# The mixers' Fourier transform over 512 tokens, factored into a step over token tiles and products over 128 tokens

## The chip, the cores and the metric
The kernel runs on one core of a Trainium2 chip. The metric is the device time of one execution in microseconds: the median of three runs before is 3320.66 us (3316.99 to 3329.31). Lower is better.

## The reference, cut to what matters
The program is a block of two layers (feed-forward, mixer, feed-forward) followed by a second block (sparse attention, mixture of experts, gated recurrence, mixture of experts). Only the mixers are touched. A mixer projects the normed tokens h (512 tokens x 1024) to 2048 columns: 256 for pooling (a), 256 for the Fourier mixer (f), and queries, keys and values. The Fourier mixer is:

```python
def fourier_mixer(f, fourier_w):
    B, S, _ = f.shape
    f4 = f.reshape(B, S, N_FOURIER_GROUPS, FOURIER_GROUP_DIM).astype(jnp.float32)
    y = jnp.real(jnp.fft.fft2(f4, axes=(1, 3), norm='ortho'))
    y = y.astype(f.dtype).reshape(B, S, FOURIER_WIDTH)
    return y @ fourier_w
```

With C and S the cosine and sine matrices over the 512 tokens, and chan the product of the 64-point channel transform with fourier_w, this is y = C f chan_cos + S f chan_sin.

## The kernel before, in words
Stages run one after another, each in a scope with a barrier at its end; a mixer stage follows the first feed-forward stage of each layer, so there are two (mixer_0, mixer_1). TensorE works through a list of output banks, numbered in order; bank number o lies in one of the 8 PSUM banks, o mod 8. `banks.open` makes TensorE wait until the bank 8 places earlier has been copied out; `banks.take` makes a copying engine wait for the matmuls. Even banks are copied by ScalarE, odd ones by VectorE (`evacuate`, lines 660 and 662), each in its own program order.

A mixer in order: the normed tokens are turned; four groups of weights project them, banks 0 to 3 (tokens x 512 columns: a and f, the tile `af`), 4 to 7 (queries), 8 to 11 (keys), 12 to 15 (values). Banks 16 and 17 hold the pooling windows (lines 974 to 981, weights "near"). Banks 18 and 19 hold chan (line 988). Banks 20 to 23 hold the token transform (line 996): for the cosine and the sine part and for each half of the 256 columns of f, four matmuls over the four token tiles with 512 columns of the DFT matrix. Their copies make the tile `timed` (in the profile: mixer_xn, whose bytes it uses). Banks 24 and 25 hold the pooling product (line 1003), banks 26 and 27 the product of `timed` with chan (line 1011), which waits for the copies of banks 22 and 23. Banks 24 to 27 are split by `take_y_high` on ScalarE (line 930) and `take_y_low` on VectorE (line 936) into a high and a low part. Then comes attention over 16 units of head and query tile (lines 1028 to 1048), and the output projection (banks 32 to 39).

The projections run as three products of numbers split into a high and a low part: ScalarE makes the high part of each weight half (`split_high`, line 780) and VectorE the low part (`split_low`, line 787), two halves ahead of TensorE's use. The matmuls of lines 974 to 1011 take fp32 operands as they are, and the profile shows each as two records. Weights come through three raw buffers (`mixer_w_raw`): load i goes to buffer i mod 3 and is issued by the sync engine (SP, line 766) once load i - 3 is no longer needed. In order the loads are 0 to 7 (weight halves of the four projection groups), 8 and 9 (near), 10 and 11 (the DFT matrix, cosine and sine, 1 MB each), 12 to 15 (weight halves 8 to 11 for the output projection), 16 (the next stage's first weights). So load 11 waits for bank 16, load 12 for bank 17, load 13 for the cosine banks. In ScalarE's and VectorE's order, split 8 stands after the copies of banks 16 to 19 and ahead of those of banks 20 to 23, and split 9 after these:

```python
            evacuate(banks, act, 0, outputs, 16, 20)
            weights.split_high(act, 8, None)
            evacuate(banks, act, 0, outputs, 20, 24)
            weights.split_high(act, 9, 16)
            take_y_high(act, 0, 4)
```

GpSimd has no work in the mixers.

Of the kernel before, what the change touches and what calls it, by code (L numbers as in the profile page):

```python
# [836 lines left out]
def mixer(chip, name, layer, lam_init, next_chunk):  # L837
# [5 lines left out]
    with Scope(nc, name) as s:  # L843
# [9 lines left out]
            loads += halves(dram["mix_w"][layer, g])  # L853
        NEAR, DFT = len(loads), len(loads) + 2
        loads += [(dram["mix_near"][a], 17 + a) for a in range(2)]
        loads += halves(dram["mix_dft"], (22, 24))
        for g in range(4, 6):
            loads += halves(dram["mix_w"][layer, g])
        loads.append((next_chunk, None))
# [18 lines left out]
        mix = [s.sb(f"mixed{i}", [P, SEQ]) for i in range(2)]  # L878
        mixT = [s.sb(f"mixedT{i}", [P, TT, P]) for i in range(2)]
        o_tok = s.sb("o_tok", [P, TT, HEADS, P])  # L880
        lam = s.sb("lam", [P, 8])
        lam_prod = s.sb("lam_prod", [P, 2, 64])
        head_gain = s.sb("head_gain", [P, HEADS])
# [21 lines left out]
        for a in range(2):  # L905
            outputs[16 + a] = [piece(pooled[:, a, :])]
            outputs[18 + a] = [piece(chan[:, a, :])]
            outputs[20 + a] = [piece(timed[:, a, :])]
            outputs[22 + a] = [piece(timed[:, 2 + a, :])]
        Y = 24  # L910
        HEAD_T = 28
        OUT = 32
# [8 lines left out]
        def head_root(act, part):  # L921

            act.wait_ge(head_var, part + 1)
            act.activation(head_stat(3, part), head_stat(2, part), ACT.Sqrt).then_inc(head_rstd, 1)

        def take_y_high(act, first, last):

# [30 lines left out]
        def _(pe):  # L958
# [26 lines left out]
            for part in range(2):  # L985
# [2 lines left out]
                    last = pe.matmul(bank[:, 256 * a:256 * a + 256], chan_dft[:, part, :], four_w[:, a, :],  # L988
                                     start=True, stop=True)
                last.then_inc(banks.computed, 1)  # L990
            for part in range(2):
                dft = weights.get(pe, DFT + part)[:, :].rearrange("p (s t) -> p s t", s=TT)
                for a in range(2):
                    bank = banks.open(pe, 20 + 2 * part + a)
                    for t in range(TT):
                        last = pe.matmul(bank[:, :], af[:, t, 256 + P * a:256 + P * a + P], dft[:, t, :],
                                         start=(t == 0), stop=(t == TT - 1))
                    last.then_inc(banks.computed, 1)
            banks.wait_for(pe, 16)
            banks.wait_for(pe, 17)  # L1000
            for a in range(2):
# [61 lines left out]
                pass  # L1063
            weights.project(pe, 5, OUT + 4, y_high, y_low, True)

        @block.scalar
        def _(act):
            norm.scalar_stats(act)
# [10 lines left out]
                    act.activation(lam[:, 2:4], lam[:, 0:2], ACT.Exp).then_inc(lam_exps, 1)  # L1079
            evacuate(banks, act, 0, outputs, 16, 20)  # L1080
            weights.split_high(act, 8, None)
            evacuate(banks, act, 0, outputs, 20, 24)
            weights.split_high(act, 9, 16)
            take_y_high(act, 0, 4)
            for step in range(U + 3):
# [34 lines left out]
        def _(dve):  # L1120
# [18 lines left out]
                    own(dve.tensor_scalar(head_gain[:, :], chip.gain("attn_head_norm", layer), 1.0 - lam_init, None, ALU.mult))  # L1139
            evacuate(banks, dve, 1, outputs, 16, 20)  # L1140
            weights.split_low(dve, 8)
            evacuate(banks, dve, 1, outputs, 20, 24)
            weights.split_low(dve, 9)
            take_y_low(dve, 0, 4)
            dve.wait_ge(alibi_loaded, 16)
# [1979 lines left out]
def constants():  # L3125

    import numpy as np
    t = np.arange(SEQ)
    near = np.zeros((4, SEQ, SEQ))
    for g, w in enumerate((2, 4, 8, 16)):  # L3130
        lo, hi = np.maximum(t - w // 2, 0), np.minimum(t + w - w // 2, SEQ)
        inside = (t[:, None] >= lo[None, :]) & (t[:, None] < hi[None, :])
        near[g] = inside / (hi - lo)[None, :] - np.eye(SEQ)
    wide = np.pad(near, ((0, 0), (0, 0), (NEIGHBOURS, NEIGHBOURS)))
    near = np.stack([wide[:, P * k:P * k + P, P * k:P * k + REACH] for k in range(TT)], 2)
    near = near.reshape(2, 2, P, TT, REACH).transpose(0, 2, 1, 3, 4).reshape(2, P, 2 * TT * REACH)
    turn = 2 * np.pi * (np.outer(t, t) % SEQ) / SEQ
    dft = np.stack([np.cos(turn), np.sin(turn)]) / math.sqrt(SEQ)
    dft = dft.reshape(2, TT, P, SEQ).transpose(2, 0, 1, 3).reshape(P, 4096)
    c = np.arange(64)  # L3140
    turn = 2 * np.pi * (np.outer(c, c) % 64) / 64
    chan = np.zeros((P, 2, P))
    for i in range(2):
        chan[64 * i:64 * i + 64, 0, 64 * i:64 * i + 64] = np.cos(turn) / 8
        chan[64 * i:64 * i + 64, 1, 64 * i:64 * i + 64] = -np.sin(turn) / 8
    gap = np.abs(np.arange(P)[:, None] + 384 - np.arange(STRIP)[None, :])
    slopes = 2.0 ** (-8.0 * (np.arange(HEADS) + 1) / HEADS)
    alibi = -slopes[None, :, None] * gap[:, None, :] * 8
    at = np.arange(P)
    masks = np.zeros((P, len(LEVELS), P), np.int32)  # L3150
    masks[:, 0] = np.eye(P)
    for l, b in enumerate(LEVELS[1:]):
        same = at[:, None] // (2 * b) == at[None, :] // (2 * b)
        masks[:, l + 1] = same & (at[:, None] // b % 2 == 0) & (at[None, :] // b % 2 == 1)
    keep = np.broadcast_to((np.arange(SEQ) % P != 0).astype(np.float32), (P, SEQ))
    moe = np.zeros((P, 512))
    moe[:, 0:P] = at[:, None] < at[None, :]
    moe[:, P:2 * P] = at
    moe[:, 296:296 + TT] = at[:, None] + P * np.arange(TT)
    moe[:, 256:272], moe[:, 272:288], moe[:, 288:288 + NOV] = P * np.arange(NE), np.arange(NE), np.arange(NOV)  # L3160
    f = np.float32
    return {"moe_const": moe.astype(f), "hgrn_masks": masks, "hgrn_keep": keep, "nsa_buckets": np.concatenate([distance_buckets(), distance_buckets()[:, ::-1]], 1), "mix_near": near.astype(f), "mix_dft": dft.astype(f), "chan_dft": chan.astype(f), "alibi": alibi.astype(f)}
# [110 lines left out]
```

## Time and profile before

| what | value |
|---|---|
| median of three runs | 3320.66 us (3316.99 to 3329.31) |
| the profiled execution, device time | 3326.29 us |
| its span, first to last instruction | 3324.4 us |
| mean granted TensorE clock | 0.981 |
| TensorE busy | 3204.6 us (96%) |
| VectorE, ScalarE, GpSimd busy | 2050.0, 1435.8, 319.5 us |
| mixer 0, mixer 1 | about 391 to 605 us, about 1366 to 1581 us |

Times of rows count from the start of the span. PE is TensorE's matmuls, PEld its weight loads, DVE is VectorE, ACT is ScalarE, POOL is GpSimd, SP the sync engine that issues the loads. In a timeline row the columns are start, duration, engine, line, operation, output and inputs, shapes and count; a bracket tells how long the engine sat idle before it and what ended that. A row with a count merges records that follow one another; its duration is from the first start to the last end.

### The profile page before, as it was taken

How to read it: one execution, taken by the hardware profiler on the slowest of the kernel's cores; microseconds unless marked ns; L12 is line 12 of the kernel's file. 1: busy time of each engine (PE TensorE's matmuls, PEld its weight loads, DVE VectorE, ACT ScalarE, POOL GpSimd, SP SyncE). 2: the span in 40 equal slices, each digit the busy share in tenths (PEclk: the TensorE clock that was granted, in tenths of full speed). 3: DMA queues.
4: the chain of work that ended last, by engine and by line, in shares of the span. 5: the costliest groups of instructions: out<-in, count | busy, mean ns of one | idle time of the engine just before them, and what ended most of it. 6: DMA issues, size and time to landing. Idle time of an engine off the chain costs nothing. (4 is left out here: it accounts for less than half of the span.)

```text
span 3324.4 us, 40625 instructions
## 1 busy us (share of the span) xinstructions
PE 3204.6 (96%) x15644; PEld 2575.3 (77%) x15644; DVE 2050.0 (62%) x2698; ACT 1435.8 (43%) x1938; POOL 319.5 (10%) x233
## 2 busy tenths in 40 slices
PE   7999999999999999999999989899999989999998
PEld 6888786788878888767788878556788778877887
DVE  5454427455445554436555554664899868868997
ACT  4222225322223222325322232473688647646885
POOL 0000000000000000000000000251143400002434
PEclk9999999999989999999999989899999999999999
DMA  5332221333223332232433223300999931219998
GB/s 197 146 151 95 100 90 52 133 152 133 114 82 146 152 134 93 106 141 33 171 149 140 109 80 129 83 1 26 375 414 412 307 101 61 64 44 382 413 414 301
DMA packets 99992, 534.18 MB, mean 161 GB/s; under 512 B 22000, under 2 KB 22896, under 8 KB 51456
## 3 DMA queue, kind: packets, MB, share of 16 engines
q1 hardware_dynamic: 89472, 494.37, 39.3%
q0 software_dynamic: 6624, 24.12, 2.6%
q10 hardware_dynamic: 3744, 13.63, 1.0%
q8 instruction: 99, 1.62, 0.2%
q14 instruction: 53, 0.43, 0.0%
HBM read 511.02 MB, written 31.02 MB: 163 GB/s over the span
## 5 line engine op out<-in xcount | busy, mean ns | idle before, releaser
L454 ACT ACTIVATE ffn_silu_gate<-ffn_gate_up 128x512 f32<-128x512 f32 x88 | 52.6, 598 | 937.4 <-PE ffn_gate_up L117 937.4
L516 DVE TENSOR_TENSOR ffn_product<-ffn_silu_gate,ffn_gate_up 128x512 f32<-128x512 f32 x88 | 60.5, 688 | 542.4 <-ACT ffn_silu_gate L454 542.4
L2890 DVE TENSOR_TENSOR moe_low<-moe_raw,moe_high 128x2048 fp32r<-128x2048 f32 x144 | 344.6, 2412 | 19.4 <-ACT moe_high L2758 18.8
L115 PE MATMUL ffn_down<-ffn_down_high,ffn_hid_high 128*128 128x512 f32 x704 | 278.8, 396 | 3.1 <-DVE x_tok L540 3.1
L2758 ACT ACTIVATE moe_high<-moe_raw 128x2048 fp32r<-128x2048 f32 x144 | 274.2, 1917 | 12.4 <-PE moe_bank L117 10.3
L540 DVE SCALAR_TENSOR_TENSOR x_tok<-ffn_down,x_tok 128x512 f32<-128x512 f32 x352 | 231.6, 685 | 75.3 <-PE ffn_down L117 71.9
L116 PE MATMUL ffn_down<-ffn_down_low,ffn_hid_high 128*128 128x512 f32 x704 | 277.5, 394 | 0.0
L117 PE MATMUL ffn_down<-ffn_down_high,ffn_hid_low 128*128 128x512 f32 x704 | 277.1, 394 | 0.0
L115 PE MATMUL ffn_gate_up<-ffn_h_high,w 128*128 128x512 f32 x704 | 276.6, 393 | 0.0
L116 PE MATMUL ffn_gate_up<-ffn_h_low,w 128*128 128x512 f32 x704 | 274.4, 390 | 0.0
L117 PE MATMUL ffn_gate_up<-ffn_h_high,w 128*128 128x512 f32 x704 | 274.2, 389 | 0.0
L115 PE MATMUL ffn_gate_up<-ffn_h_high,ffn_gate_up_high 128*128 128x512 f32 x704 | 273.9, 389 | 0.0
L116 PE MATMUL ffn_gate_up<-ffn_h_low,ffn_gate_up_high 128*128 128x512 f32 x704 | 273.9, 389 | 0.0
L117 PE MATMUL ffn_gate_up<-ffn_h_high,ffn_gate_up_low 128*128 128x512 f32 x704 | 273.9, 389 | 0.0
L1370 POOL MEMSET nsa_k_tok<- 128x1984 f32 x1 | 1.8, 1751 | 2111.5 <-PE nsa_bank L1457 2111.5
L115 PEld LDWEIGHTS ffn_down<-ffn_down_high,ffn_hid_high 128*128 128x128 f32 x704 | 134.7, 191 | 32.5 <-DVE x_tok L540 4.4
L117 PEld LDWEIGHTS ffn_down<-ffn_down_high,ffn_hid_low 128*128 128x128 f32 x704 | 134.3, 191 | 28.5
L116 PEld LDWEIGHTS ffn_down<-ffn_down_low,ffn_hid_high 128*128 128x128 f32 x704 | 134.6, 191 | 28.1
L115 PE MATMUL moe_bank<-moe_high,moe_xT_high 128*128 128x512 f32 x384 | 154.4, 402 | 0.0
L117 PEld LDWEIGHTS ffn_gate_up<-ffn_h_high,w 128*128 128x128 f32 x704 | 132.4, 188 | 27.7
L116 PEld LDWEIGHTS ffn_gate_up<-ffn_h_low,w 128*128 128x128 f32 x704 | 132.7, 189 | 26.7
L117 PEld LDWEIGHTS ffn_gate_up<-ffn_h_high,ffn_gate_up_low 128*128 128x128 f32 x704 | 132.1, 188 | 27.5
(640 smaller groups left out, 7365.1 us busy)
## 6 DMA issues: line engine op xcount, KB each, us to landing
moe_raw<-in_moe_w SPq DMA_DIRECT2D x192, 1024.0 KB, 8.6
ffn_raw_gate_up<-in_ffn_gate_up SPq DMA_DIRECT2D x85, 1024.0 KB, 6.0
ffn_ada_w<-in_ada_w SPq DMA_DIRECT2D x32, 1536.0 KB, 7.0
ffn_raw_down<-in_ffn_down SPq DMA_DIRECT2D x88, 512.0 KB, 3.4
mixer_w_raw<-in_mix_w SPq DMA_DIRECT2D x22, 1024.0 KB, 5.2
hgrn_w_raw<-in_hgrn_w SPq DMA_DIRECT2D x19, 1024.0 KB, 5.1
nsa_w_raw<-in_nsa_w SPq DMA_DIRECT2D x13, 1024.0 KB, 6.2
moe_y<-moe_y ACTq DMA_DIRECT2D x26, 512.0 KB, 8.0
```

Of the source, the lines that this page charges most:

```text
L115: pe.matmul(out, lhsT[0], rhs[0], start=first, stop=False)
L116: pe.matmul(out, lhsT[0], rhs[1], start=False, stop=False)
L117: return pe.matmul(out, lhsT[1], rhs[0], start=False, stop=last)
L454: act.activation(silu_gate[slot][:, :], gate_up_ps[2 * slot][:, :], ACT.Silu).then_inc(silu_done, 1)
L516: dve.tensor_tensor(product[slot][:, :], silu_gate[slot][:, :], gate_up_ps[2 * slot + 1][:, :], ALU.mult)\
L540: dve.scalar_tensor_tensor(out=xs, in0=down_ps[o % 4][:, :], scalar=0.5, in1=xs, op0=ALU.mult, op1=ALU.add).then_inc(x_added, 1)
L1370: pool.memset(cmp_bias, MASKED).then_inc(bias_filled, 1)
L2758: act.activation(high[n % SPLITS][:, :, :], raw[n % RAWS][:, :, :], ACT.Copy).then_inc(high_ready, 1)
L2890: dve.tensor_tensor(low[n % SPLITS][:, :, :], raw[n % RAWS][:, :, :], high[n % SPLITS][:, :, :].bitcast(FP32), ALU.subtract)\
```

## The change: what it does
Write the output frequency as k = 4m + r (r from 0 to 3, m from 0 to 127) and the token as n = 128 t + p. The sum over the token tile t has only the factors 1, -1, i and -i, and depends on r alone. So a step over the four tiles of f, by additions and subtractions, makes four combinations: the sum of all four tiles, the sum of the even tiles less that of the odd ones, and the differences of tiles 0 and 2 and of 1 and 3. These run on GpSimd, in four instructions, into buffers that attention uses later (`sc[1]`, `ex[0]`). What is left is, for each class r, a product over the 128 tokens of a tile with a 128 x 256 matrix (128 cosines, 128 sines); r = 1 and 3 take two such products each, of the two differences. A mixer's 16 matmuls of 512 columns become 12 of 256 columns. The DFT constants become 12 matrices of 128 x 128 (128 x 1536, 0.75 MB) in one load in place of two loads of 1 MB, and the loads behind it move up one place.

Banks 20 to 23 now hold, for each half of f's columns, r = 0 and 2 (even bank, ScalarE) and r = 1 and 3 (odd bank, VectorE). Each is copied in two instructions of 256 elements, which write every fourth element of a row of `timed`. TensorE waits once for GpSimd's third counted instruction before the transform. Lines 1003, 1011 and all after them are unchanged.

```diff
--- before.py
+++ after.py
@@ -853,7 +853,7 @@
             loads += halves(dram["mix_w"][layer, g])
         NEAR, DFT = len(loads), len(loads) + 2
         loads += [(dram["mix_near"][a], 17 + a) for a in range(2)]
-        loads += halves(dram["mix_dft"], (22, 24))
+        loads.append((dram["mix_dft"], 24))
         for g in range(4, 6):
             loads += halves(dram["mix_w"][layer, g])
         loads.append((next_chunk, None))
@@ -878,6 +878,9 @@
         mix = [s.sb(f"mixed{i}", [P, SEQ]) for i in range(2)]
         mixT = [s.sb(f"mixedT{i}", [P, TT, P]) for i in range(2)]
         o_tok = s.sb("o_tok", [P, TT, HEADS, P])
+        folds = sc[1][:, :, :].rearrange("p a t -> p (a t)").rearrange("p (f c) -> p f c", f=4)
+        even_odd = ex[0][:, 0, :].rearrange("p (f c) -> p f c", f=2)
+        summed, folded = s.sem("summed"), s.sem("folded")
         lam = s.sb("lam", [P, 8])
         lam_prod = s.sb("lam_prod", [P, 2, 64])
         head_gain = s.sb("head_gain", [P, HEADS])
@@ -905,8 +908,6 @@
         for a in range(2):
             outputs[16 + a] = [piece(pooled[:, a, :])]
             outputs[18 + a] = [piece(chan[:, a, :])]
-            outputs[20 + a] = [piece(timed[:, a, :])]
-            outputs[22 + a] = [piece(timed[:, 2 + a, :])]
         Y = 24
         HEAD_T = 28
         OUT = 32
@@ -922,6 +923,16 @@
 
             act.wait_ge(head_var, part + 1)
             act.activation(head_stat(3, part), head_stat(2, part), ACT.Sqrt).then_inc(head_rstd, 1)
+
+        def take_timed(eng, a, odd):
+
+            bank = banks.take(eng, 20 + 2 * a + odd)
+            dst = timed.rearrange("p (c a) (m r) -> p c a m r", c=2, r=4)[:, :, a, :, :]
+            src = bank[:, :].rearrange("p (r c m) -> p r c m", r=2, c=2)
+            for r in range(2):
+                at = dst[:, :, :, odd + 2 * r]
+                ins = eng.tensor_copy(at, src[:, r, :, :]) if odd else eng.activation(at, src[:, r, :, :], ACT.Copy)
+            ins.then_inc(banks.evacuated[odd], 1)
 
         def take_y_high(act, first, last):
 
@@ -988,14 +999,19 @@
                     last = pe.matmul(bank[:, 256 * a:256 * a + 256], chan_dft[:, part, :], four_w[:, a, :],
                                      start=True, stop=True)
                 last.then_inc(banks.computed, 1)
-            for part in range(2):
-                dft = weights.get(pe, DFT + part)[:, :].rearrange("p (s t) -> p s t", s=TT)
-                for a in range(2):
-                    bank = banks.open(pe, 20 + 2 * part + a)
-                    for t in range(TT):
-                        last = pe.matmul(bank[:, :], af[:, t, 256 + P * a:256 + P * a + P], dft[:, t, :],
-                                         start=(t == 0), stop=(t == TT - 1))
-                    last.then_inc(banks.computed, 1)
+            dft = weights.get(pe, DFT)[:, 0:6 * 256].rearrange("p (f n) -> p f n", f=6)
+            pe.wait_ge(folded, 3)
+            for a in range(2):
+                sums, others, evens, odds = [folds[:, f, P * a:P * a + P] for f in range(4)]
+                bank = banks.open(pe, 20 + 2 * a)
+                pe.matmul(bank[:, 0:256], sums, dft[:, 0, :], start=True, stop=True)
+                pe.matmul(bank[:, 256:512], others, dft[:, 1, :], start=True, stop=True).then_inc(banks.computed, 1)
+                bank = banks.open(pe, 21 + 2 * a)
+                for r in range(2):
+                    at = bank[:, 256 * r:256 * r + 256]
+                    pe.matmul(at, evens, dft[:, 2 + 2 * r, :], start=True, stop=False)
+                    last = pe.matmul(at, odds, dft[:, 3 + 2 * r, :], start=False, stop=True)
+                last.then_inc(banks.computed, 1)
             banks.wait_for(pe, 16)
             banks.wait_for(pe, 17)
             for a in range(2):
@@ -1063,6 +1079,17 @@
                 pass
             weights.project(pe, 5, OUT + 4, y_high, y_low, True)
 
+        @block.gpsimd
+        def _(pool):
+            for t in range(TT):
+                banks.wait_for(pool, t)
+            first, second = af[:, 0:2, 256:512], af[:, 2:4, 256:512]
+            pool.tensor_tensor(even_odd, first, second, ALU.add).then_inc(summed, 1)
+            pool.tensor_tensor(folds[:, 2:4, :], first, second, ALU.subtract).then_inc(folded, 1)
+            pool.wait_ge(summed, 1)
+            pool.tensor_tensor(folds[:, 0, :], even_odd[:, 0, :], even_odd[:, 1, :], ALU.add).then_inc(folded, 1)
+            pool.tensor_tensor(folds[:, 1, :], even_odd[:, 0, :], even_odd[:, 1, :], ALU.subtract).then_inc(folded, 1)
+
         @block.scalar
         def _(act):
             norm.scalar_stats(act)
@@ -1079,7 +1106,8 @@
                     act.activation(lam[:, 2:4], lam[:, 0:2], ACT.Exp).then_inc(lam_exps, 1)
             evacuate(banks, act, 0, outputs, 16, 20)
             weights.split_high(act, 8, None)
-            evacuate(banks, act, 0, outputs, 20, 24)
+            for a in range(2):
+                take_timed(act, a, 0)
             weights.split_high(act, 9, 16)
             take_y_high(act, 0, 4)
             for step in range(U + 3):
@@ -1139,7 +1167,8 @@
                     own(dve.tensor_scalar(head_gain[:, :], chip.gain("attn_head_norm", layer), 1.0 - lam_init, None, ALU.mult))
             evacuate(banks, dve, 1, outputs, 16, 20)
             weights.split_low(dve, 8)
-            evacuate(banks, dve, 1, outputs, 20, 24)
+            for a in range(2):
+                take_timed(dve, a, 1)
             weights.split_low(dve, 9)
             take_y_low(dve, 0, 4)
             dve.wait_ge(alibi_loaded, 16)
@@ -3134,9 +3163,11 @@
     wide = np.pad(near, ((0, 0), (0, 0), (NEIGHBOURS, NEIGHBOURS)))
     near = np.stack([wide[:, P * k:P * k + P, P * k:P * k + REACH] for k in range(TT)], 2)
     near = near.reshape(2, 2, P, TT, REACH).transpose(0, 2, 1, 3, 4).reshape(2, P, 2 * TT * REACH)
-    turn = 2 * np.pi * (np.outer(t, t) % SEQ) / SEQ
-    dft = np.stack([np.cos(turn), np.sin(turn)]) / math.sqrt(SEQ)
-    dft = dft.reshape(2, TT, P, SEQ).transpose(2, 0, 1, 3).reshape(P, 4096)
+    def waves(r):
+        turn = 2 * np.pi * (np.outer(np.arange(P), 4 * np.arange(P) + r) % SEQ) / SEQ
+        return np.cos(turn) / math.sqrt(SEQ), np.sin(turn) / math.sqrt(SEQ)
+    (cos0, sin0), (cos1, sin1), (cos2, sin2), (cos3, sin3) = [waves(r) for r in range(4)]
+    dft = np.concatenate([cos0, sin0, cos2, sin2, cos1, sin1, -sin1, cos1, cos3, sin3, sin3, -cos3], 1)
     c = np.arange(64)
     turn = 2 * np.pi * (np.outer(c, c) % 64) / 64
     chan = np.zeros((P, 2, P))
```

## Rows read from the trace of the kernel before
**Rows 1.** The page, part 1: busy time of an engine, share, instructions.
```profile
PE 3204.6 (96%) x15644; PEld 2575.3 (77%) x15644; DVE 2050.0 (62%) x2698; ACT 1435.8 (43%) x1938; POOL 319.5 (10%) x233
```

**Rows 2.** Busy time by stretch (stretch, length, engines, granted clock, DMA share, GB/s).
```profile
491.60:505.20 13.60, 13.60 (x34) 6.13 (x34) 3.58 (x3) 4.41 (x5) 0.00 (x0) 1.00 0.53 190
...
603.70:608.60 4.90, 0.40 (x3) 0.01 (x1) 2.82 (x7) 0.96 (x3) 0.00 (x0) 1.00 0.30 89
608.60:611.00 2.40, 2.26 (x10) 1.89 (x11) 2.08 (x6) 1.51 (x4) 0.00 (x0) 0.64 1.05 435
```

**Rows 3.** Timeline of TensorE, mixer 0, 490 to 515 us.
```profile
490.03 1.99 PE L988 MATMUL mixer_bank<-mixer_small,mixer_chan_dft 128*128 128x256 f32 x8
491.87 13.90 PE L996 MATMUL mixer_bank<-mixer_w_raw,mixer_af 128*128 128x512 f32 x32
505.60 1.88 PE L1003 MATMUL mixer_bank<-mixer_xn,mixer_small 128*128 128x512 f32 x4
507.31 7.03 PE L1011 MATMUL mixer_bank<-mixer_xn 128*128 128x512 f32 x16
```

**Rows 4.** Timeline of the other engines, mixer 0, 488 to 506 us.
```profile
488.57 0.33 SPq L766 DMA_DIRECT2D mixer_w_raw<-in_mix_dft  x1
...
490.14 16.45 SPq L766 DMA_DIRECT2D mixer_w_raw<-in_mix_w  x4
...
497.11 1.91 ACT L780 ACTIVATE w<-mixer_w_raw 128x2048 fp32r<-128x2048 f32 x1 [5.31 <-DMA mixer_w_raw<-in_mix_w]
...
499.06 2.29 DVE L787 TENSOR_TENSOR w<-mixer_w_raw,w 128x2048 fp32r<-128x2048 f32 x1 [6.30 <-ACT w L780]
...
501.26 0.68 DVE L662 COPY mixer_xn<-mixer_bank 128x512 f32<-128x512 f32 x1
```

**Rows 5.** Issue to landing (us, last): at 488.57, 490.14 and 1464.16.
```profile
mixer_w_raw<-in_mix_dft SPq DMA_DIRECT2D x1, 1024.0 KB, 4.9
...
mixer_w_raw<-in_mix_w SPq DMA_DIRECT2D x1, 1024.0 KB, 6.9
...
mixer_w_raw<-in_mix_dft SPq DMA_DIRECT2D x1, 1024.0 KB, 5.1
```

**Rows 6.** Timeline of mixer 1, 1464 to 1490 us.
```profile
1464.16 0.33 SPq L766 DMA_DIRECT2D mixer_w_raw<-in_mix_dft  x1
...
1467.46 13.90 PE L996 MATMUL mixer_bank<-mixer_w_raw,mixer_af 128*128 128x512 f32 x32
...
1482.91 7.03 PE L1011 MATMUL mixer_bank<-mixer_xn 128*128 128x512 f32 x16
```

**Rows 7.** Groups of instructions by line and shape: busy us, mean ns | idle before.
```profile
L1738 DVE COPY nsa_probsT<-nsa_bank 128x256 f32<-128x256 f32 x8 | 3.4, 424 | 1.8 <-PE nsa_bank L1495 1.8
...
L1689 DVE COPY nsa_k_tok<-nsa_cmp_rows 128x248 f32<-128x248 f32 x2 | 0.7, 371 | 0.1
...
L1597 ACT ACTIVATE nsa_probsT<-nsa_bank 128x256 f32<-128x256 f32 x8 | 3.1, 383 | 17.2 <-PE nsa_bank L1495 17.2
```

**Rows 8.** Timeline of VectorE in the sparse attention: two copies in a row.
```profile
2075.47 1.28 DVE L662 COPY nsa_k_tok<-nsa_bank 128x512 f32<-128x512 f32 x2
```

**Rows 9.** Groups of instructions of GpSimd by line and shape.
```profile
L2852 POOL TENSOR_SCALAR moe_first_pick<-moe_const,moe_place,moe_member 128x128 f32<-128x128 f32 x16 | 53.1, 3324 | 0.0
...
L1339 POOL TENSOR_TENSOR nsa_q_tok<-nsa_q_tok,nsa_cmp_fac 128x496 f32<-128x496 f32 x2 | 2.9, 1480 | 2.8 <-DVE nsa_cmp_fac L1710 2.8
```

**Rows 10.** Timeline of mixer 0's projections, 421 to 433 us.
```profile
421.61 0.69 DVE L662 COPY mixer_af<-mixer_bank 128x512 f32<-128x512 f32 x1 [4.75 <-PE mixer_bank L117]
423.63 2.29 DVE L787 TENSOR_TENSOR mixer_w_low<-mixer_w_raw,mixer_w_high 128x2048 fp32r<-128x2048 f32 x1 [1.32 <-ACT mixer_w_high L780]
...
432.75 0.39 PE L117 MATMUL mixer_bank<-mixer_h_high,mixer_w_low 128*128 128x512 f32 x1
```

## Prediction

> **What bounds the kernel now.** I read the shares of the engines first: TensorE is busy 96% of the 3324.4 us span, GpSimd 10% [rows 1]. So the end moves only by what TensorE gets back, and a stage must be read for what TensorE waits for in it. In the busy time by stretch, TensorE is busy for all 13.60 us of mixer 0's Fourier transform over the tokens, at granted clock 1.00 (2.4 GHz), while DMA takes half of what it could [rows 2]. The timeline shows the same: 32 records of line 996 without a gap, then lines 1003 and 1011, none with a wait [rows 3]. Each of the 16 fp32 matmuls of a mixer is two records. From the first of line 996 to the first of line 1003 it is 505.60 - 491.87 = 13.73 us, 0.429 us a record. ScalarE and VectorE have time to spare there [rows 4]. So these 13.73 us, twice in the program, are on the path, and what is saved stays saved if nothing else is late.
>
> **The change, part by part.**
>
> *Matmuls.* 16 of 512 columns become 12 of 256 columns: 32 records become 24. The trace has this form: line 988 runs 8 records of 128x256 from 490.03 until line 996 begins at 491.87, 0.23 us a record [rows 3]. Half of the 512-column record would be 0.215. So 24 records take 5.52 us (5.15 at the least), and TensorE gives back 13.73 - 5.52 = 8.21 us per mixer. With nothing late, line 1003 would begin at 491.87 + 5.52 = 497.39, and line 1011, 1.71 us later [rows 3], at 499.10 instead of 507.31.
>
> *What is late next.* Line 1011 waits for all four transform banks to be copied out. Ahead of those copies, in the program order of ScalarE and VectorE, stands the split of the next weight half (split 8), which waits for its load. Before, that load was issued at 490.14 and landed 6.9 us later [rows 4, 5], ScalarE began at 497.11, and the copies came after it. If that stayed, the saving would halve. But the change also takes one of the two DFT loads out, so the half of weights moves up into its place in SP's queue: the issue at 488.57, which waits for the first near bank and landed in 4.9 us although the next load followed 1.57 us behind [rows 4, 5]. That neighbour stays, so I take 4.9: landing at 493.47. Mixer 0 then goes:
> ScalarE begins 0.07 us after landing, as before (497.04 to 497.11), at 493.54, and takes 1.91: 495.45. VectorE begins 0.04 later (497.11 + 1.91 = 499.02 to 499.06): 495.49. Its next copy begins 2.20 after (499.06 to 501.26): 497.69 [rows 4].
> VectorE now has four copies of 128x256 instead of two of 128x512. Rows of that form take 0.424 us, on ScalarE 0.383 [rows 7]. Two copies in a row of 0.682 take 1.28 [rows 8], so one begins 0.08 before the other's end, and four end at 497.69 + 3 x 0.34 + 0.42 = 499.13. With a handover of 0.05, line 1011 begins at 499.18, just behind TensorE's own 499.10. ScalarE's four end near 497.1, or a little after bank 22's matmuls, and decide nothing.
> Saved in mixer 0: 507.31 - 499.18 = 8.13 us. In mixer 1 the place in the queue is issued at 1464.16 and landed in 5.1 [rows 5, 6]; the same steps give 1464.16 + 5.1 + 0.07 + 1.91 + 0.04 + 2.20 + 1.44 + 0.05 = 1474.97, against TensorE's own 1467.46 + 7.23 = 1474.69, and against 1482.91 before [rows 6]: 7.94 us.
>
> *The strided copies.* They write every fourth element, 16 bytes apart, in place of a contiguous row; no row has such a write. The low end is the contiguous form (0.424 us); the high end is that 256 spread elements cost what 512 contiguous ones do (0.69, the copy at 501.26 [rows 4]), 0.27 more for each of four: 1.07 us per mixer. The nearest row is a VectorE copy of 128x248 that reads elements 64 bytes apart, in 0.371 us [rows 7], no dearer than contiguous ones, so I take the low end.
> The Trainium skill (Advanced Engine Details and Errata, Memory Cachelines) says that SBUF has lines of 16 bytes and that accesses that go to a new line each time pay a penalty. Every write here would. The row contradicts it for reads; no run here shows it for writes.
>
> *GpSimd.* Four two-input operations a mixer, of 512, 512, 256 and 256 elements, wait for the fourth bank of the first projection, copied out at 421.61 + 0.69 = 422.30 [rows 10]. A two-input row of 496 elements takes 1.48 us; the dearest elementwise row of GpSimd is 3.32 [rows 9]. So 4 to 13 us, done by 436. TensorE asks for the result at 491.8: 55 us of cover at the least. GpSimd has nothing else in the mixer, and the two buffers written are first used by attention. Cost: nothing; without cover it would be the 4 to 13 us.
> GpSimd's reads fall beside VectorE's split at 423.63, which has two SBUF inputs. TensorE uses that split's result from 432.75, and it was done at 425.92 [rows 10]. The Trainium skill (SBUF — State Buffer, Who interferes with whom) has such pairs block one another. That would push the split by the length of one GpSimd operation, and 6.8 us of slack takes even 3.32, so the sum is the same by either.
>
> *The rest.* Each mixer loads 0.75 MB of DFT instead of 2 MB; DMA is not what TensorE waits for here. The later loads keep their order and come earlier. The second split (9) loads as before at 490.14 and lands at 497.04, ScalarE is free then; VectorE's split 9 and the first two y copies end near 503, 3 us before attention, at about 499.2 + 6.9 = 506.1, asks for them. Attention and what follows keep their inner waits and move as a block. The wait that TensorE gains (for GpSimd) has only the transform queued behind it. It is met.
>
> *Sum.* 8.13 + 7.94 = 16.1 us off the profiled execution (3324.4 us of span, 3326.29 of device time, 5.6 or 0.17% above the median of 3320.66, so the saving carries over as it is): 3320.66 - 16.1 = 3304.6, in round numbers 3305.
>
> **The rivals.**
> *Spread writes are dear.* VectorE's copies at 0.69 make line 1011 1.07 us later per mixer: 13.9 us saved, 3307. For it: no row shows that such writes are free. Against it: the row of spread reads [rows 7]. It is what the rule of the Trainium skill on memory lines would give.
> *The load gains nothing.* It lands when it did (497.04), because the transfer is held up by something that the queue does not show: the whole chain is 3.57 us later in mixer 0, 3.4 in mixer 1, and 9.1 us are saved, 3312. For it: before, that very transfer took 6.9 us. Against: it was second in the queue then, and the first took 4.9. If the first place took 6.9, it would be 2 us per mixer, 3309. TensorE would stand 3.5 us at line 1011; after 4.9 us of near idleness at a stage's end its granted clock was 0.64 over the next 2.4 us [rows 2], about 0.9 us more a mixer.
> *More than reckoned.* 256-column records at 0.215 and copies that overlap better than two in a row: TensorE alone then gives 8.58 us a mixer, 17.2 in all, 3303.5.
> *Slower.* GpSimd becomes the bound: TensorE stands at its new wait until the fourth operation ends. It costs from 69 us after 422.3 on, one for one, and the kernel is slower than before from 77 us on, some 19 us an operation: at 100 us line 1011 is at 422.3 + 100 + 7.2 = 529.5, 22 us late in each mixer: 3365. For it: GpSimd's 3.32 us for 128 elements shows that its price is not by size. Against: that is a sixth of 19.
>
> **How the numbers follow.** The forecast (3305) has 0.74, of its own between 3302 and 3308; dear writes 0.11; the load that gains little or nothing 0.08; more than reckoned 0.05; slower 0.02. About 0.5%, or 16.6 us, is what a measurement can tell here (the three runs of before lie 12 us apart): the limit is 3304.1, just under the forecast. Two in five of the forecast's chance (0.30) lie beyond it, with nearly all of the better case (0.04) and a little of the dear writes (0.02): 0.36. Slower, with a stray reading, 0.03; within, the rest, 0.61. The range takes in the rivals of less saving, and the scatter of a median of few runs (some 4 us) on both sides: 3299 to 3313.
>
> **What would show it.** Right: 24 records of 128x256 at about 0.23 us in place of line 996's 32; line 1011 begins 7.3 us after the transform's first record, where it was 15.4; the weight load before split 8 issued with the first near bank and landed in about 5 us; GpSimd's four operations over before 440 us; the granted clock 1.00 throughout. Wrong: VectorE copies of 128x256 well over 0.42 us; ScalarE's split 8 beginning later than 2 us after the transform's first record; a TensorE wait ended by GpSimd; or attention, which I moved as a block, taking longer than before.

## The result and the profile after

The changed kernel takes 3316.03 us (median of 18 runs, 3308.7 to 3321.9); the kernel before, in 18 runs beside it, 3326.13 us (3316.99 to 3341.02). The ratio is 0.9970, 95% interval [0.9960, 0.9979]: faster by 7 to 13 us, and 11 us above the forecast of 3305. Comparisons of the same kernel in two later experiments gave 0.9969 [0.9957, 0.9981] and 0.9963 [0.9949, 0.9977].

The profiled execution of the changed kernel has a span of 3319.5 us (before: 3324.4). Its shares of the engines, to be held against [rows 1] (busy us, share, instructions):

```profile
PE 3193.8 (96%) x15628; PEld 2576.0 (78%) x15628; DVE 2053.8 (62%) x2702; ACT 1437.1 (43%) x1942; POOL 334.2 (10%) x241
```

TensorE has 10.8 us less work and 16 matmul records fewer; GpSimd has 14.7 us more in eight instructions. This says little: whether TensorE used the time is seen only in the mixer. Timeline of TensorE there, against [rows 3] (start, length, then what; in brackets the idle time ahead of it):

```profile
494.70 0.59 PE L1007 MATMUL mixer_bank<-mixer_w_raw,mixer_scores 128*128 128x256 f32 x2
...
499.45 0.59 PE L1013 MATMUL mixer_bank<-mixer_w_raw,mixer_scores 128*128 128x256 f32 x2
499.88 1.88 PE L1019 MATMUL mixer_bank<-mixer_xn,mixer_small 128*128 128x512 f32 x4
502.83 7.10 PE L1027 MATMUL mixer_bank<-mixer_xn 128*128 128x512 f32 x16 [1.07 <-issue]
...
1457.56 0.59 PE L1007 MATMUL mixer_bank<-mixer_w_raw,mixer_scores 128*128 128x256 f32 x2
...
1465.60 7.11 PE L1027 MATMUL mixer_bank<-mixer_xn 128*128 128x512 f32 x16 [0.98 <-issue]
```

Line numbers have moved: the transform is now lines 1007 to 1013, and the two products (1003 and 1011 before) are 1019 and 1027. The transform's 24 records last 499.88 - 494.70 = 5.18 us, 0.216 each, where 32 took 13.73. The second product begins 8.13 us after the transform's first record, where it was 15.44; in mixer 1 8.04, where it was 15.45. So 7.31 + 7.41 = 14.7 us are gained there, and a new wait of about 1 us stands ahead of the product. What that wait is for is in the timelines of SyncE, ScalarE and VectorE, against [rows 4]:

```profile
491.41 9.67 SPq L766 DMA_DIRECT2D mixer_w_raw<-in_mix_w  x4
...
496.49 1.91 ACT L780 ACTIVATE w<-mixer_w_raw 128x2048 fp32r<-128x2048 f32 x1 [1.85 <-DMA mixer_w_raw<-in_mix_w]
498.31 2.06 ACT L934 ACTIVATE mixer_xn<-mixer_bank 128x256 f32<-128x256 f32 x4
...
498.43 2.29 DVE L787 TENSOR_TENSOR w<-mixer_w_raw,w 128x2048 fp32r<-128x2048 f32 x1 [2.83 <-ACT w L780]
500.64 2.09 DVE L934 COPY mixer_xn<-mixer_bank 128x256 f32<-128x256 f32 x4
```

The chain is the one that the prediction drew: load, ScalarE's split, VectorE's split, VectorE's four copies, product. The copies end at 502.73, and line 1027 begins at 502.83. They took 2.09 us where 1.44 had been put. The load was issued 3.29 us ahead of the transform, as the first load was before, and took (issue to landing, against [rows 5]):

```profile
mixer_w_raw<-in_mix_w SPq DMA_DIRECT2D x1, 1024.0 KB, 5.1
```

The granted clock is 1.00 throughout (busy time by stretch, columns as in [rows 2]):

```profile
494.70:502.80 8.10, 7.06 (x29) 5.13 (x27) 5.06 (x7) 6.31 (x8) 0.00 (x0) 1.00 0.66 233
502.80:510.00 7.20, 7.17 (x18) 3.09 (x20) 4.10 (x4) 1.13 (x3) 0.00 (x0) 1.00 1.01 377
```

GpSimd's new work ends 63 us before TensorE asks for it, but its second operation and one of VectorE's were slowed (timelines of GpSimd and VectorE, mixer 0):

```profile
425.32 1.30 POOL L1087 TENSOR_TENSOR mixer_exps<-mixer_af 128x512 f32<-128x512 f32 x1 [423.72 <-DVE mixer_af L662]
426.58 3.34 POOL L1088 TENSOR_TENSOR mixer_scores<-mixer_af 128x512 f32<-128x512 f32 x1
429.88 0.79 POOL L1090 TENSOR_TENSOR mixer_scores<-mixer_exps 128x256 f32<-128x256 f32 x1
430.62 0.73 POOL L1091 TENSOR_TENSOR mixer_scores<-mixer_exps 128x256 f32<-128x256 f32 x1
...
426.47 2.30 DVE L787 TENSOR_TENSOR mixer_w_low<-mixer_w_raw,mixer_w_high 128x2048 fp32r<-128x2048 f32 x1 [1.32 <-ACT mixer_w_high L780]
428.69 1.37 DVE L1161 TENSOR_TENSOR mixer_lam_prod<-mixer_small 128x128 f32<-128x128 f32 x1
```

### The profile page after: what moved, and what is told of

It reads as the page before. It is cut to its first block and busy times, and to the rows that moved or that the text cites. A ratio compares the mean times of both kernels' runs of the same rounds, so it can differ in the third digit from the quotient of the medians.

```text
span 3319.5 us, 40609 instructions
## 1 busy us (share of the span) xinstructions
PE 3193.8 (96%) x15628; PEld 2576.0 (78%) x15628; DVE 2053.8 (62%) x2702; ACT 1437.1 (43%) x1942; POOL 334.2 (10%) x241
## 5 line engine op out<-in xcount | busy, mean ns | idle before, releaser
L116 PEld LDWEIGHTS ffn_gate_up<-ffn_h_low,ffn_gate_up_high 128*128 128x128 f32 x704 | 132.1, 188 | 27.6
```

Source lines behind the costliest of these rows:

```text
L116: pe.matmul(out, lhsT[0], rhs[1], start=False, stop=False)
```

## The experiments

The question left by the profile is a sum: the mixers give 14.7 us, the medians show 10.1. Theory A: what the mixers give reaches the end one for one, and the difference is scatter. Theory B: a part is given back after the mixers. Each "+" below is the time from the transform's first record to the second product's first, in mixer 0 and mixer 1; "after it" is the time from that product to the next stage's first normalisation row (98.8 us in the first profile of before). The ratio, with its 95% interval, is to runs of the kernel before made beside that run; r1 to r4, r5 to r8, r9 to r11, r12 to r14, and r15 with r16 share one set of these each. It can differ by some us from what the medians give.

| run | the edit to the changed kernel | + (us) | after it (us) | median (us) | ratio to before |
|---|---|---|---|---|---|
| r1 | none | 8.15, 8.21 | 99.3, 98.8 | 3311.58 | 0.9969 [0.9957, 0.9981] |
| r2 | transform four times | 22.44, 22.44 | 99.1, 99.7 | 3342.3 | 1.0062 [1.0050, 1.0074] |
| r3 | copies ahead of split 8 | 6.90, 6.89 | 99.1, 98.7 | 3313.16 | 0.9973 [0.9962, 0.9984] |
| r4 | a second load put back | 11.89, 11.76 | 101.0, 100.5 | 3327.14 | 1.0010 [1.0001, 1.0018] |
| r5 | contiguous copies | 7.50, 7.35 | 99.2, 99.9 | 3314.16 | 0.9960 [0.9944, 0.9976] |
| r6 | GpSimd's work eight times | 8.14, 8.17 | 99.6, 102.3 | 3318.7 | 0.9978 [0.9964, 0.9992] |
| r7 | r3, and one copy for two | 6.90, 6.90 | 98.8, 103.6 | 3313.61 | 0.9968 [0.9956, 0.9981] |
| r8 | r7, and products at stage starts | 6.90, 6.89 | 98.8, 98.8 | 3301.42 | 0.9925 [0.9909, 0.9942] |
| r9 | late modulation stores | 8.15, 8.19 | 99.2, 98.8 | 3315.5 | 0.9978 [0.9967, 0.9989] |
| r10 | r8 and r9 | 6.90, 6.90 | 98.8, 98.7 | 3305.72 | 0.9946 [0.9931, 0.9961] |
| r12 | before, with r8's products | 15.45, 15.45 | 98.8, 98.7 | 3322.44 | 0.9998 [0.9987, 1.0009] |
| r15 | none | 8.14, 8.19 | 99.2, 98.8 | 3312.36 | 0.9963 [0.9949, 0.9977] |
| r16 | r8's products alone | 8.11, 8.17 | 99.3, 101.2 | 3310.35 | 0.9953 [0.9936, 0.9971] |

**The same kernel again, and four times the transform.** r1 changes nothing. r2:

```diff
-                pe.matmul(bank[:, 0:256], sums, dft[:, 0, :], start=True, stop=True)
-                pe.matmul(bank[:, 256:512], others, dft[:, 1, :], start=True, stop=True).then_inc(banks.computed, 1)
+                for again in range(4):
+                    pe.matmul(bank[:, 0:256], sums, dft[:, 0, :], start=True, stop=True)
+                    last = pe.matmul(bank[:, 256:512], others, dft[:, 1, :], start=True, stop=True)
+                last.then_inc(banks.computed, 1)
...
-                for r in range(2):
+                for r in (0, 1) * 4:
```

> The changed kernel as it is, beside the others of this series on one chip. Two theories. One: what the mixers save (line 1027 begins 8.1 us after the transform's first record where it was 15.4, 14.7 us in all) arrives at the end whole, and the 10 us of the first comparison are scatter: 14 to 15 us below the kernel before, give or take that scatter. Two: about a third is given back behind the transform, by a TensorE clock that falls in later stages: 10 us again.

> The changed kernel with the 12 matmuls of the transform run four times over (the same values). 96 records at 0.216 us are 20.7 us, then line 1019's 1.7, so line 1027 begins 22.4 us after the first record instead of 8.1. Theory one (the mixers' time reaches the end one for one): 28.7 us above the changed kernel of this series, 14 above the kernel before. Theory two (a third lost on the way): about 20 above the changed kernel.

TensorE of r2, mixer 0:

```profile
496.76 0.59 PE L1008 MATMUL mixer_bank<-mixer_w_raw,mixer_scores 128*128 128x256 f32 x2
...
519.20 7.03 PE L1029 MATMUL mixer_bank<-mixer_xn 128*128 128x512 f32 x16
```

The product came 14.3 us later in each mixer than in r1, 28.5 in all, and the median 30.7 later. So time put into the transform reaches the end whole; nothing downstream takes up a third of it. But against before, r2 is slower by 18.3 us by medians and 20.6 by the ratio, where its window is 14.0 longer. r1's own gain is 12.4 by medians and 10.3 by the ratio, so it does not decide between A and B.

**The copies.** r5 leaves the output's token order out, so that each copy writes contiguous runs of 128 elements:

```diff
-            dst = timed.rearrange("p (c a) (m r) -> p c a m r", c=2, r=4)[:, :, a, :, :]
+            dst = timed.rearrange("p (c a) (r m) -> p c a m r", c=2, r=4)[:, :, a, :, :]
```

> The changed kernel with the copies of banks 20 to 23 written contiguously instead of to every fourth element; this leaves out the ordering of the output tokens of the transform. If spread writes are dear, VectorE's four copies, 2.09 us now, take 1.44 (rows of the contiguous form: 0.42 each), and line 1027 begins 7.4 us after the transform's first record instead of 8.1: 1.3 us in all. If the copies are long for another reason (two engines at once, the source in PSUM), they stay at 2.09 and nothing moves.

Timelines of ScalarE, VectorE and TensorE of r5, mixer 0 (the last row is the product's first four records, where the view ends):

```profile
500.75 1.19 ACT L934 ACTIVATE mixer_xn<-mixer_bank 128x256 f32<-128x256 f32 x4
...
503.09 1.41 DVE L934 COPY mixer_xn<-mixer_bank 128x256 f32<-128x256 f32 x4
...
504.60 1.96 PE L1027 MATMUL mixer_bank<-mixer_xn 128*128 128x512 f32 x4 [0.44 <-issue]
```

Four contiguous copies take 1.41 us on VectorE, against 2.09, and 1.19 on ScalarE, against 2.06. The 1.44 of the prediction was the price of contiguous writes to 0.03 us; the spread ones cost 0.68 us more. The product moves by about as much: from 8.15 to 7.50 in mixer 0, from 8.21 to 7.35 in mixer 1.

**The copies taken off the path.** r3 puts ScalarE's and VectorE's split 8 behind the copies; r7 does that and copies a bank in one instruction of 512 elements instead of two of 256:

```diff
-            weights.split_high(act, 8, None)
...
+            weights.split_high(act, 8, None)
...
-            weights.split_low(dve, 8)
...
+            weights.split_low(dve, 8)
```

```diff
-            for r in range(2):
-                at = dst[:, :, :, odd + 2 * r]
-                ins = eng.tensor_copy(at, src[:, r, :, :]) if odd else eng.activation(at, src[:, r, :, :], ACT.Copy)
+            at = dst[:, :, :, odd::2].rearrange("p c m r -> p r c m")
+            ins = eng.tensor_copy(at, src) if odd else eng.activation(at, src, ACT.Copy)
```

> The changed kernel with the copies of banks 20 to 23 moved ahead of split 8 on ScalarE and VectorE. If the load and the split ahead of the copies are what line 1027 waits for, TensorE becomes the bound: line 1027 begins 6.9 us after the transform's first record (5.2 and 1.7), 1.1 earlier per mixer, 2.3 us in all. If the copies themselves are the bound, it begins after bank 23's last matmul and two copies, no earlier than 7.2.

> Copies ahead of split 8, as in the run before of that kind, and one instruction of 512 elements a bank instead of two of 256. Line 1027 begins 6.9 us after the transform's first record, as there, since TensorE is the bound. By the window it is 2.4 us below the changed kernel; the end showed nothing of that in the run before, so within scatter of it.

TensorE of r3, mixer 0:

```profile
498.48 1.88 PE L1019 MATMUL mixer_bank<-mixer_xn,mixer_small 128*128 128x512 f32 x4
500.20 7.03 PE L1027 MATMUL mixer_bank<-mixer_xn 128*128 128x512 f32 x16
```

The wait is gone, and the product stands at +6.90, TensorE's own time (5.18 + 1.72). The window gives 2.5 us more than the changed kernel's. The medians (3313.2, 3313.6) show none of it: 2.5 us is below what these comparisons resolve.

**The load.** r4 loads a second megabyte where the change took a load out, and TensorE waits for it as before:

```diff
+        loads.append((dram["mix_w"][layer, 4, :, 0:2048], 24))
...
+                if a == 1:
+                    weights.get(pe, DFT + 1)
```

> The changed kernel with a second load of 1 MB (of data that nothing reads) behind the DFT load, so that the weight half of split 8 stands again where it stood before the change, behind the near bank 17. If its place in the queue set the gain, split 8 begins 5.2 us after the transform's first record instead of 1.8, line 1027 at about 11.5 instead of 8.1, and the time rises by 6.9 us. If the place does not matter, nothing moves.

ScalarE and TensorE of r4, mixer 0, and its busy time by stretch (columns as in [rows 2]):

```profile
499.86 1.91 ACT L780 ACTIVATE w<-mixer_w_raw 128x2048 fp32r<-128x2048 f32 x1 [5.72 <-DMA mixer_w_raw<-in_mix_w]
...
506.10 8.80 PE L1030 MATMUL mixer_bank<-mixer_xn 128*128 128x512 f32 x16 [4.83 <-issue]
```

```profile
499.40:506.10 6.70, 1.87 (x5) 0.59 (x4) 4.20 (x5) 5.14 (x6) 0.00 (x0) 1.00 0.84 297
506.10:508.00 1.90, 1.90 (x3) 0.91 (x4) 1.28 (x1) 1.74 (x3) 0.00 (x0) 0.64 0.97 379
508.00:510.00 2.00, 2.00 (x4) 0.69 (x3) 2.00 (x3) 0.00 (x0) 0.00 (x0) 0.50 0.58 221
510.00:512.00 2.00, 2.00 (x6) 0.97 (x5) 0.34 (x1) 0.49 (x1) 0.00 (x0) 0.99 0.77 254
```

ScalarE's split 8 begins 5.65 us after the transform's first record, not 1.79: the earlier split does come from the removed load. TensorE then stands 4.83 us, and behind that wait its granted clock falls to 0.64 and 0.50 (1.2 GHz): the product's 16 records take 8.80 us instead of 7.10. The two mixers are 10.9 us longer than r1's, the median 15.6; I had expected about 7. The changed kernel's wait of 1 us leaves the clock at 1.00, one of 4.83 does not.

**GpSimd.** r6 does the four operations eight times over:

```diff
-            pe.wait_ge(folded, 3)
+            pe.wait_ge(folded, 24)
...
+            for again in range(8):
+                if again > 0:
+                    pool.wait_ge(folded, 3 * again)
...
```

> The changed kernel with GpSimd's four operations run eight times over (the same values); TensorE waits for the last. Eight times 6 us from about 425 end near 475, before the transform at 494. If GpSimd is hidden, line 1027 begins 8.1 us after the transform's first record and the time is that of the changed kernel. If its accesses slow VectorE's splits enough to hold TensorE, the projections get longer, by up to some us a mixer.

Its product stands at +8.14 and +8.17, as without the seven rounds: GpSimd is hidden even at eight times the work (the ratio's interval overlaps that of the first comparison). It met more of VectorE's splits (GpSimd and VectorE of r6, mixer 0; 0.74 and 2.29 alone):

```profile
441.03 2.78 POOL L1093 TENSOR_TENSOR mixer_scores<-mixer_exps 128x256 f32<-128x256 f32 x1
...
440.41 2.80 DVE L787 TENSOR_TENSOR w<-mixer_w_raw,w 128x2048 fp32r<-128x2048 f32 x1 [6.96 <-ACT w L780]
```

**The stall in mixer 1's attention.** "After it" is 100 to 104 us in mixer 1 of several changed kernels: late in attention all engines stand for some us at one place. I took this for the missing gain, on the theory that instructions come late because SyncE's small modulation stores begin then. r9 holds these stores (and in mixer 1 the store of zeros that goes with them) until attention's last value product, r10 adds that to r8, and r11, r13 and r14 are single executions of the kernel before.

```diff
+            sp.wait_ge(values_done, U)
```

> The changed kernel; SyncE issues the small-packet modulation stores of a mixer (line 288) only when all of attention's value products are done, instead of early in attention. Theory (an instruction fetch late behind those small packets makes mixer 1's attention stand still): from the product's first record to the next stage is about 98.8 us in mixer 1 as it was before the change, instead of 99.3 to 103.6, and the median falls by about 2 us, to 3314 (3311 to 3316). Rival (the stall has nothing to do with the stores): the stall shows again in the profile at the same place, or the time is that of the changed kernel, 3316. A second rival: the stores, now issued later, hold up the loads of the next stage behind them on SyncE, and the stage after the mixer begins 1 to 3 us later in both mixers: 3318 to 3322.

> The kernel before, one look. If the stall late in mixer 1's attention belongs to the changed kernel, then product to next stage is 98.8 us in both mixers here as in the first profile of before, and the mixers last 214.4 and 214.8 us. If it comes and goes in every kernel, mixer 1 may show 99.5 to 103 us here.

> The copies ahead of the split, one copy fewer, ten short identity products at the start of each normalisation stage (as in r8_awake), and the late stores of r9_late_stores. If the late stores take the stall out: 3299 (3296 to 3302), 2 us under r8_awake's 3301.4. If they do nothing: 3301. If they hold up later loads: 3303 to 3307.

r9's mixer 1 shows no stall (98.8), nor does r10's, but the medians are not lower: 3315.5 and 3305.72. (The second lies where I had put stores that hold up later loads; r9's does not.) And the kernel before has the stall: its four profiles give 98.8, 100.8, 103.8 and 99.3 us. TensorE in the third (r13), mixer 1:

```profile
1518.29 0.66 PE L1038 MATMUL mixer_bank<-ident,mixer_mixed 128*128 128x128 f32 x4 [1.03 <-issue]
...
1523.37 0.66 PE L1038 MATMUL mixer_bank<-ident,mixer_mixed 128*128 128x128 f32 x4 [2.23 <-DVE mixer_mixed L1167]
```

So this theory fell: the stall comes and goes in both kernels and can't be what the change gives back. Its cause stays open; r15 has early stores and no stall either.

**The rest of the program.** r13 and r14 also ask for the length of the stages outside the mixers.

> The kernel before, one look, for the length of its stages. If the changed kernel is longer outside the mixers, then the stages other than the mixers sum here to about 2875 us, 5 less than the 2879.6 us that they have in the mean over nine changed kernels; if not, to about 2880, as in the two profiles of before so far (2879.7 and 2880.4).

> As r13_before_third: 2875 us outside the mixers if the change costs something elsewhere, 2880 if not.

They sum to 2879.7, 2880.4, 2874.6 and 2877.0 us in four profiles of before, and to 2886.8, 2874.6, 2882.1 and 2874.8 in four with the changed mixers (after, r1, r9, r15). One kernel's own profiles lie up to 12 us apart; the means, 2877.9 and 2879.6, differ by less than that can tell. r13 gave the 2875 that I had put for a cost elsewhere, r14 a value between the two. The two mixers together last 429.2, 431.9, 434.1 and 430.3 us before, and 417.0, 415.4, 416.0 and 415.5 after: 15.4 us less in the mean, the window's 14.7 and the stall's luck.

**The low clock at the stage starts.** A normalisation stage leaves TensorE nearly idle at its start. r8 gives it ten short identity products there:

```diff
+        for _ in range(10):
+            pe.matmul(self.banks[0][:, 0:P], self.chip.ident[:, :], self.chip.ident[:, :], start=True, stop=True)
```

> The same with ten short matmuls by the identity, whose result nothing reads, at the start of each of the eight stages that begin with a norm, while TensorE waits for it. Theory one: the stretches of half clock that follow the idle time at these stage starts are lost time, and their number, which differs from run to run, is the scatter in which the transform's last few us drown. Then the low stretches at these starts go or get shorter, the mean granted clock rises from 0.981, the time falls by some 10 us (up to 1.7 per low stretch of 3.4), and the runs lie closer together. Theory two: the low clock there costs nothing, since the norm's chain sets the pace: the time stays.

> The kernel before, with nothing of the change, and ten short identity products at the start of each normalisation stage (as in r8_awake). If what the changed kernel fails to show of its 14.7 us goes to more low granted clock that the change itself brings, then these products should be worth less here than on the changed kernel (r7_one_copy to r8_awake: 12 us): 4 to 8 us, 3316 to 3320. Rival (the low clock at the stage starts is every kernel's alike, and the rest of the gain is lost in something else or in the comparison): the same 9 to 12 us as there, 3312 to 3315 against a before of 3324.

> The changed kernel with the ten short identity products at the start of each normalisation stage and nothing else. These products gave the kernel before 2 us (r12_before_awake). Theory (with them the low clock at the stage starts no longer takes back a part of what the mixers give): the distance to r12_before_awake's 3322.4 is the window's 14.6 us, so 3308 (3305 to 3310), and they are worth 7 us here. Rival (they are worth 2 us here too, and what r8_awake had more came from its copies): 3313 to 3315.

The first 10 us of mixer 0's stage, by stretch, in r7 and then in r8:

```profile
393.20:397.20 4.00, 1.50 (x6) 1.07 (x7) 3.62 (x10) 1.75 (x4) 0.00 (x0) 0.80 0.72 238
397.20:403.20 6.00, 6.00 (x36) 5.40 (x36) 4.83 (x8) 4.35 (x7) 0.00 (x0) 0.85 1.01 421
```

```profile
396.40:400.40 4.00, 3.85 (x29) 3.30 (x30) 3.64 (x10) 1.99 (x5) 0.00 (x0) 1.00 0.76 238
400.40:406.40 6.00, 5.74 (x39) 4.81 (x38) 4.94 (x9) 4.24 (x7) 0.00 (x0) 1.00 1.01 419
```

The clock stays at 1.00 there (at a later stage start r8 still has 0.57, from 1567 to 1571 us), and r8 beats both kernels: 0.9925 [0.9909, 0.9942], 12.2 us under r7. But the same products are worth nothing that shows on the kernel before (0.9998 [0.9987, 1.0009]), though the clock there is 1.00 too at that place, and 2 us of median on the changed kernel (r15 to r16). Neither of my two expectations for r12 held, and r16 fell between its two. That the low clock takes back what the mixers give is thus not shown by these pairs; why the products are worth 12 us only together with the copies in front is open.

> The changed kernel once more, for its distance from before on one chip with r16. The window gives 14.6 us. If the missing part is real, the gain is 9 to 11 us as over the 24 runs so far; if it was scatter, 13 to 16.

r15's interval, 0.9949 to 0.9977, is a gain of 8 to 17 us and holds the window's 14.6. Its medians differ by 15.2, its ratio gives 12.3. By itself it decides neither way.

**The comparisons together.** By the ratios, all ten comparisons without the short products (the first, r1 to r7, r9 and r15) fall short of what their windows give: by 2 to 8 us, when the 3.3 us of r4's two slower products are set aside. Eight of the ten intervals leave the window's gain out. The ten share five sets of before, but the mean of each set falls short too, so this is more than scatter. It is no share of the saving either: r2, whose window is longer than before's, falls short by 6.6 us, r1 by 4.2 and r3 by 8.1. So A falls, and B holds in another form than a share: a cost of some 5 us that comes with the change.

The mean granted clocks of the runs hint at where it goes. Over 85 runs of the changed kernel and its variants (the first comparison, r1, r3, r5 to r7, r9, r15) the mean is 0.9809, over the 96 runs of before in the experiments 0.9818. Within one kernel, a run with 0.001 less took about 2.5 us longer, so about 2 of the 5 us go with the lower clock (an estimate from these figures). And with the short products in both kernels nothing is missing: against r12, the ratios of r16, r10 and r8 make 15.0, 17.3 and 24.3 us, where the windows give 14.6, 17.1 and 17.1, and the clocks are alike (0.985 to 0.986). So the low clock outside the mixers is the likeliest taker of the missing time. It is argued and not shown: all three rest on r12 alone, and no profile shows in which stage the time goes.

## Why the prediction was wrong

It forecast 3304.6 before rounding; 3316.0 came out, 11.4 us more, beyond the range (3299 to 3313). Two steps failed and one term was mis-sized; neither step alone would have left the range, both together do. By its own steps:

*The sum's base: 5.5 us, the first step that failed.* It took 16.1 us off the median of three runs, 3320.66, and called the distance of the profiled execution (3326.29) small enough to carry over. Over 18 runs the kernel before has 3326.13; the other batches of before have medians of 3322.5 to 3327.6, and its three later profiled runs took 3324.8, 3326.6 and 3329.7. The three runs were low, by more than the 4 us that the range allowed for such a median, and the profiled execution was typical. Taken off its own execution, as all durations were, the sum gives 3326.29 - 16.1 = 3310.2, inside the range.

*The spread copies: 1.35 us, a term mis-sized.* Predicted +7.31 and +7.51, measured +8.13 and +8.04. In mixer 0, of 0.82 us, 0.65 is VectorE's four copies (2.09 for 1.44), and 0.12 a split 8 that began 1.79 instead of 1.67 us after the transform's first record. r5 shows that the order of the writes is the cause. The value lies between the two bounds (0 and 1.07 us): I had taken the low end by a row of spread reads [rows 7], and reads don't price writes. The rival of dear writes was nearer in its mechanism. The Trainium skill (Advanced Engine Details and Errata, Memory Cachelines) says that accesses that take a new 16-byte line each time are penalised; for these writes the runs agree, at 0.68 us for four copies of 256 elements on VectorE.

*What reaches the end: 4.6 us, the second step that failed; its cause is open.* The prediction had "what is saved stays saved" and attention and what follows moving "as a block". From 3326.13, 14.7 us less is 3311.4, inside the range; 3316.0 came. The interval of the first comparison, 7 to 13 us, leaves 14.7 out, and all ten comparisons fall short. Attention itself did move as a block: the last matmul of mixer 0's stage starts 96.51 us after the product, where it was 96.40. From the product to the next stage mixer 0 takes 99.2 to 99.3 us in five profiles with the changed copies, and 98.8 to 98.9 in four of before, so another 0.3 us stands at the stage's end. The other 4 us are in no window that was read. Adding the saving to the end one for one, with no term for a loss, was the step; what takes the time is not shown.

*Records of TensorE.* 24 at 0.216, not 0.23: half of the 512-column record, the lower bound. It changed nothing, because the copies decided.

*The load.* Right: it moved up in the queue and landed in 5.1 us (4.9 put), and r4 shows that the removed load is the reason. Its price if wrong was put at 3.5 us a mixer and 0.9 for the clock; r4 measured 3.6 to 3.7 and 1.7.

*GpSimd.* Right: over at 431.4 us, predicted before 436, and hidden even at eight times the work. The pair of GpSimd and VectorE did block each other, though not as drawn. The split itself kept its length (2.30); the GpSimd operation beside it took 3.34 instead of 1.30 us, and VectorE's next one 1.37, where it took (timeline of VectorE before)

```profile
425.84 0.28 DVE L1133 TENSOR_TENSOR mixer_lam_prod<-mixer_small 128x128 f32<-128x128 f32 x1
```

This is what the Trainium skill (SBUF — State Buffer, Who interferes with whom) says of two engines that share a port; TensorE waits for neither, so it cost nothing.

*The waits and the clock.* The transform met its new wait; the granted clock stayed at 1.00 through it and the product. The one wait that the change added on the path, 1 us ahead of the product, is the copies', as the prediction's chain had it, 0.08 us long there.

## What to carry to other kernels

Subtract a saving from the execution that it was read from, or from many runs: here a median of three was 5.5 us low, a third of the saving. When several comparisons fall short on the same side, take them together before calling one of them scatter. Where an output is written in a new order, price the copy by a row that writes so; a spread read says nothing of it. A copy that a product waits for belongs ahead of work that nobody waits for yet, though a gain of 1 us a mixer needs more runs to show than were made here.

## What the runs showed of the hardware that was not expected

Writes 16 bytes apart cost ScalarE 2.06 us for four copies of 128x256 against 1.19, and VectorE 2.09 against 1.41. After a wait of 4.83 us (TensorE was busy for 1.87 of the 6.70 us ahead of the product), TensorE's granted clock was 0.64 and then 0.50 for the next 4 us, which is 1.7 us on 7.1; after 1.07 us it stayed at 1.00. Two-input operations of GpSimd took 2.8 to 3.3 us instead of 0.7 to 1.3 beside a split of VectorE, and the split 2.3 to 2.8 instead of 2.29. Ten short products at the stage starts held the clock at 1.00 at mixer 0's start, in three kernels, and gained 0, 2 and 12 us: a higher granted clock in one stretch isn't yet time gained at the end.
